# A hybrid decoder trunk on eight cores: attention steps one at a time, or two at a time

### What is the reference?

```python
def sink_attention(q, k, v, dist, mask, sinks):
    s = jnp.einsum('...qkgd,...skd->...kgqs', q, k, preferred_element_type=jnp.float32) * scale
    s = jnp.where(mask, s - slopes * dist.astype(jnp.float32), NEG_INF)
    m = jnp.maximum(s.max(-1, keepdims=True), sink)
    p = jnp.exp(s - m)
    denom = p.sum(-1, keepdims=True) + jnp.exp(sink - m)
    p = (p / denom).astype(v.dtype)
    return jnp.einsum('...kgqs,...skd->...qkgd', p, v)
...
for l in range(DEPTH):
    q, k, v, g_a, b_g, u, g_c = split_projection(xp, w_in[l])    # u = c_gate * h_conv
    o_att = prompt_window_attention(q, k, v, sinks[l])           # 128 queries against 256 keys
    cy, c_state = causal_conv(u, conv_w[l], ...)
    xp = combine(xp, o_att, b_g * cy, g_a, g_c, w_out[l], ln_g[l], ln_b[l])
    # combine: LayerNorm(alpha*x + concat(o_att*silu(g_a), conv*silu(g_c)) @ w_out)
```

### Which lines change?

The steps are put into the list in pairs `g`: the eight transposes of pair `g-1`, then the eight products with V of pair `g-2`, then the four score matmuls of pair `g`, then two pieces of filler, the normalisation of pair `g` (now an item N of its own), and the rest of the filler of this pair. The two steps' scores lie in the two halves of a bank, the transposes of a pair in one bank of 1024 bf16 columns, which ScalarE copies in one instruction. VectorE begins with the bias of a pair when all four score matmuls are done. The filler is spread over the pairs of a chunk; where a pair spans two chunks, the filler of the older chunk stands before it.

```diff
--- before.py
+++ after.py
@@ -125,45 +125,36 @@
     return out
 
 
+def pair(kind, steps, g):
+
+    return [(kind,) + steps[i] + (i,) for i in (2 * g, 2 * g + 1)] if g >= 0 else []
+
+
 def mixed_order(l):
 
-    per_c = NPB - 1 - l
     npc = len(full_pieces(l))
     ncv = len(conv_pieces(l))
     order = [("G", 0, p) for p in range(npc)] + [("Q", 0, p) for p in range(npc)]
     steps = [(c, bi) for c in range(8) for bi in range(l + 1, NPB)]
     n = len(steps)
+    first = [min(g for g in range(n // 2) if c in (steps[2 * g][0], steps[2 * g + 1][0])) for c in range(8)]
     filler = []
-    left = steps_left = 0
-    tail = []
-    for i in range(n + 3):
-        if i < n:
-            c, bi = steps[i]
-            if bi == l + 1:
-                order += filler
-                filler = [("CC", c, p) for p in range(ncv)] + [("CH", c, p) for p in range(ncv)]
-                if c + 1 < 8:
-                    filler += [("G", c + 1, p) for p in range(npc)] + [("Q", c + 1, p) for p in range(npc)]
-                filler += [("CB", c, p) for p in range(npc)] + [("CG", c, p) for p in range(npc)]
-                left = (6 if c + 1 < 8 else 0) + 12
-                steps_left = per_c
-            order.append(("S", c, bi, i))
-        if steps_left > 0:
-            pull = -(-left // steps_left)
-            order += filler[:pull]
-            filler = filler[pull:]
-            left -= pull
-            steps_left -= 1
-        here = order
-        if i >= n:
+    for g in range(n // 2):
+        if g in first:
             order += filler
-            filler = []
-            here = []
-            tail.append(here)
-        if 0 <= i - 2 < n:
-            here.append(("T",) + steps[i - 2] + (i - 2,))
-        if 0 <= i - 3 < n:
-            here.append(("PV",) + steps[i - 3] + (i - 3,))
+        order += pair("T", steps, g - 1) + pair("PV", steps, g - 2) + pair("S", steps, g)
+        if g in first:
+            c = first.index(g)
+            filler = [("CC", c, p) for p in range(ncv)] + [("CH", c, p) for p in range(ncv)]
+            if c + 1 < 8:
+                filler += [("G", c + 1, p) for p in range(npc)] + [("Q", c + 1, p) for p in range(npc)]
+            filler += [("CB", c, p) for p in range(npc)] + [("CG", c, p) for p in range(npc)]
+            slots = (first + [n // 2])[c + 1] - g
+        pull = -(-len(filler) // slots)
+        slots -= 1
+        order += filler[:2] + pair("N", steps, g) + filler[2:pull]
+        filler = filler[pull:]
+    tail = [pair("T", steps, n // 2 - 1) + pair("PV", steps, n // 2 - 2), pair("PV", steps, n // 2 - 1)]
     order += [("UC", 0, 0), ("UC", 1, 0)]
     return order + output_order(l, tail)
 
@@ -359,8 +350,8 @@
         Spf = [sb("Sp%d" % i, [128, 514], F32) for i in range(2)]
         Sp = [t[:, 0:514].rearrange("p (e s) -> p e s", e=2) for t in Spf]
         Pb = [sb("Pb%d" % i, [128, 2, 256], BF16) for i in range(2)]
-        PTsbf = [sb("PTsb%d" % i, [128, 512], BF16) for i in range(2)]
-        PTsb = [t[:, :].rearrange("p (e s q) -> p e s q", e=2, s=2) for t in PTsbf]
+        PTsbf = sb("PTsb", [128, 1024], BF16)
+        PTsb = [PTsbf[:, 512 * i:512 * (i + 1)].rearrange("p (e s q) -> p e s q", e=2, s=2) for i in range(2)]
         qall = sb("qbuf", [128, 2 * MC], BF16)
         qbuf = [qall[:, i * MC:(i + 1) * MC] for i in range(2)]
         st_negm = [sb("negm%d" % i, [128, 2], F32) for i in range(3)]
@@ -486,9 +477,10 @@
                         e.wait_ge(*GR.free[GR.at[l, "Q", c, len(full) - 1]])
                         e.wait_ge("z_sum", 4 * first_block(l))
                         for ee in range(2):
-                            e.wait_ge("biased", 2 * (gs - 1) + ee + 1)
+                            if i % 2 == 0:
+                                e.wait_ge("biased", 2 * (gs - 1) + ee + 1)
                             e.wait_ge("ht_copy", 2 * first_block(l))
-                            h.matmul(ps[4 + ee][:, 0:256],
+                            h.matmul(ps[4 + ee][:, (i % 2) * 256:(i % 2 + 1) * 256],
                                      lhsT=qbuf[c % 2][ee * 64:(ee + 1) * 64, (bi - 1) * 128:bi * 128],
                                      rhs=kT[ee * 64:(ee + 1) * 64, kc2, (bi - 1) * 128:(bi + 1) * 128],
                                      start=True, stop=True).then_inc(sems["scores"], 1)
@@ -497,11 +489,12 @@
                         gs = steps0 + i
                         e.wait_ge("const_dve", 2)
                         e.wait_ge("p_done", 2 * gs + 2)
-                        e.wait_ge("pt_sbuf", gs)
+                        e.wait_ge("pt_sbuf", gs // 2)
                         e.wait_ge("s_pt", 8 * l)
                         for ee in range(2):
                             for sc in range(2):
-                                ins = h.transpose(out=ps6h[:, (ee * 2 + sc) * 128:(ee * 2 + sc + 1) * 128],
+                                o = (i % 2) * 512 + (ee * 2 + sc) * 128
+                                ins = h.transpose(out=ps6h[:, o:o + 128],
                                                   in_=Pb[i % 2][:, ee, sc * 128:(sc + 1) * 128], identity=identb[:, :])
                         ins.then_inc(sems["pt_psum"], 1)
                     elif kind == "PV":
@@ -509,7 +502,7 @@
                         gs = steps0 + i
                         kc2 = c // 4
                         r = i % 2
-                        e.wait_ge("pt_sbuf", gs + 1)
+                        e.wait_ge("pt_sbuf", gs // 2 + 1)
                         e.wait_ge(*GR.free[GR.at[l, "V", NPB - 2, 1]])
                         e.wait_ge("v_new", 4 * l + 2)
                         e.wait_ge("gated", gs - 1 if i >= 2 else steps0)
...
@@ -737,10 +730,11 @@
                     elif kind == "T":
                         _, c, bi, i = item
                         gs = steps0 + i
+                        if i % 2 == 0:
+                            continue
                         e.wait_ge("pt_psum", gs + 1)
-                        e.wait_ge("pv_done", gs - 1 if i >= 2 else steps0)
-                        h.copy(out=PTsb[i % 2][:, :, :, :],
-                               in_=ps6h[:, 0:512].rearrange("p (e s q) -> p e s q", e=2, s=2)).then_inc(sems["pt_sbuf"], 1)
+                        e.wait_ge("pv_done", gs - 1)
+                        h.copy(out=PTsbf[:, :], in_=ps6h[:, 0:1024]).then_inc(sems["pt_sbuf"], 1)
                     elif kind == "LN":
                         _, k, _ = item
                         K = first_block(l) + k
@@ -885,19 +879,6 @@
                 old = SPENT[l]
                 blocks = z_blocks(l)
 
-                def normalise(i):
-
-                    gs = steps0 + i
-                    r = i % 2
-                    e.wait_ge("exp_done", 2 * gs + 2)
-                    h.reciprocal(out=st_rden[r][:, :], in_=st_den[r][:, :]).then_inc(sems["recip"], 1)
-                    e.wait_ge("recip", gs + 1)
-                    e.wait_ge("pt_psum", gs - 1 if gs >= 2 else 0)
-                    for ee in range(2):
-                        h.tensor_scalar(out=Pb[r][:, ee, :], in0=Sp[r][:, ee, 0:256],
-                                        scalar1=st_rden[r][:, ee:ee + 1], scalar2=None,
-                                        op0=ALU.mult).then_inc(sems["p_done"], 1)
-
                 for item in ORDER[l]:
                     kind = item[0]
                     if kind == "S":
@@ -908,18 +889,26 @@
                         e.wait_ge("const_pool", 16 * 2)
                         e.wait_ge("p_done", 2 * (gs - 2) + 2 if gs >= 2 else 0)
                         for ee in range(2):
-                            e.wait_ge("scores", 2 * gs + ee + 1)
+                            e.wait_ge("scores", 2 * (gs + 1 - i % 2) + ee + 1)
                             h.scalar_tensor_tensor(out=Sp[r][:, ee, 0:256], in0=dm[:, tbl, :],
-                                                   scalar=slope(head_of(c, ee)), in1=ps[4 + ee][:, 0:256],
+                                                   scalar=slope(head_of(c, ee)), in1=ps[4 + ee][:, r * 256:(r + 1) * 256],
                                                    op0=ALU.mult, op1=ALU.add).then_inc(sems["biased"], 1)
                         e.wait_ge("sink_col", gs + 1)
                         e.wait_ge("biased", 2 * gs + 2)
                         h.tensor_reduce(out=st_negm[r][:, :], in_=Sp[r][:, :, :], axis=AX.X, op=ALU.max,
                                         negate=True).then_inc(sems["neg_max"], 1)
-                        if i >= 1:
-                            normalise(i - 1)
-                        if i == 8 * (NPB - 1 - l) - 1:
-                            normalise(i)
+                    elif kind == "N":
+                        _, c, bi, i = item
+                        gs = steps0 + i
+                        r = i % 2
+                        e.wait_ge("exp_done", 2 * gs + 2)
+                        h.reciprocal(out=st_rden[r][:, :], in_=st_den[r][:, :]).then_inc(sems["recip"], 1)
```

(8 more changed lines are left out.)

### What does the profiler show before the change?

How to read it: one execution, slowest core, us unless ns; L and a number is a source line. 1 busy time by engine, 2 the same in 40 slices (tenths; PEclk the granted TensorE clock), 3 DMA queues, 4 the chain that set the end, 5 groups by cost and what they waited for, 6 DMA issues and landing times.

```text
span 2836.2 us, 53954 instructions; the slowest of 8 cores (2823.9 to 2836.2 us)
## 1 busy us (share of the span) xinstructions
PE 2696.9 (95%) x18176; PEld 1419.8 (50%) x18176; DVE 1629.7 (57%) x3982; ACT 990.3 (35%) x2750; POOL 151.3 (5%) x286
## 2 busy tenths in 40 slices
PE   5999999999999999999899999999999999999997
PEld 4644444444446555555444655555444644444443
DVE  2255555566782565555578356565667445555568
ACT  1133333343332334333343233433333233333320
POOL 0000000000000000000000000000000000000000
PEclk8999999999999999999999999999999999999999
DMA  7433333335344333433433543444353544444443
GB/s 211 79 53 68 60 54 67 53 53 150 121 129 96 67 60 68 68 54 67 103 129 123 124 74 65 71 75 68 61 164 123 124 77 82 72 84 75 87 133 121
DMA packets 60379, 256.21 MB, mean 90 GB/s; under 512 B 6992, under 2 KB 12560, under 8 KB 47616
## 3 DMA queue, kind: packets, MB, share of 16 engines
q0 software_dynamic: 43680, 145.18, 30.5%
q1 hardware_dynamic: 14976, 101.10, 9.8%
q10 hardware_dynamic: 1456, 6.49, 0.7%
HBM read 356.19 MB, written 45.78 MB: 142 GB/s over the span
## 4 chain that ended last, share of the span: by engine, by line
PE 79%; DVE 10%; issue 4%; DMA 3%; ACT 3%; DVEq 0%; POOL 0%; ACTq 0%; POOLq 0%
PE ps L459 53%; PE ps L567 15%; PE ps L691 3%; PE ps L491 2%; PE ps L520 2%; PE ps L504 2%; DMA sb_wbuf<-win 2%; DVE sb_scr L1068 1%; DVE sb_scr L1072 1%; ACT sb_scr L806 1%; DMA sb_bufA<-ck 1%; DMA sb_bufB<-ck 1%; ACT sb_Sp L734 1%; PE ps L661 1%; PE ps L590 1%
## 5 line engine op out<-in xcount | busy, mean ns | idle before, releaser
L459 PE MATMUL ps<-sb_bufA,sb_wbuf 128*128 128x512 bf16 (+5 forms) x4864 | 916.1, 345 | 18.1 <-DVE sb_bufB L1048 12.2
L459 PE MATMUL ps<-sb_bufB,sb_wbuf 128*128 128x512 bf16 (+7 forms) x4864 | 843.9, 328 | 19.4 <-DVE sb_bufA L1048 19.4
L459 PEld LDWEIGHTS ps<-sb_bufA,sb_wbuf 128*128 128x128 bf16 x4864 | 433.2, 98 | 449.4 <-issue 26.3
L459 PEld LDWEIGHTS ps<-sb_bufB,sb_wbuf 128*128 128x128 bf16 x4864 | 410.0, 98 | 416.2 <-issue 33.8
L734 ACT ACTIVATE sb_Sp<-sb_Sp,sb_negm 128x257 f32<-128x257 f32 x608 | 306.1, 505 | 676.6 <-DVE sb_negm L917 676.6
L912 DVE SCALAR_TENSOR_TENSOR sb_Sp<-sb_dm,ps 128x256 f32<-128x256 bf16 x608 | 227.4, 415 | 57.4 <-PE ps L491 56.3
L742 ACT COPY sb_PTsb<-ps 128x512 bf16<-128x512 bf16 x304 | 176.6, 581 | 213.6 <-PE ps L504 211.9
L1122 POOL DMA_DIRECT2D sb_wbuf<-win x208 | 110.3, 530 | 2395.2 <-PE ps L459 1628.2
L917 DVE TENSOR_REDUCE sb_negm<-sb_Sp 128x2 f32<-128x514 f32 x304 | 209.4, 689 | 41.4 <-ACT sb_Sp L730 12.5
L567 PE MATMUL ps<-sb_wres,sb_bufB 128*128 128x512 bf16 x960 | 226.1, 386 | 7.3 <-DVE sb_bufB L1107 4.4
L897 DVE TENSOR_SCALAR sb_Pb<-sb_Sp,sb_rden 128x256 bf16<-128x256 f32 x608 | 188.3, 352 | 55.0 <-DVE sb_rden L893 52.9
(11 more groups left out here) (173 smaller groups left out, 2258.5 us busy)
## 6 DMA issues: line engine op xcount, KB each, us to landing
sb_wbuf<-win POOLq DMA_DIRECT2D x208, 512.0 KB, 5.3
sb_wres<-wout POOLq DMA_DIRECT2D x48, 512.0 KB, 8.1
xres<-sb_bufA SPq DMA_DIRECT2D x20, 1024.0 KB, 3.9
sb_bufB<-xres SPq DMA_DIRECT2D x18, 1024.0 KB, 4.9
sb_bufA<-xin SPq DMA_DIRECT2D x11, 1024.0 KB, 5.6
xres<-sb_bufB SPq DMA_DIRECT2D x10, 1024.0 KB, 4.4
sb_bufA<-xres SPq DMA_DIRECT2D x9, 1024.0 KB, 5.4
y<-sb_bufB SPq DMA_DIRECT2D x8, 1024.0 KB, 3.9
```

Of the source, the lines that this page charges most:

```text
L459: ins = h.matmul(ps[bank][:, 0:n], lhsT=w[:, kc, :], rhs=hcols(l, kc, s, n), start=(kc == 0), stop=(kc == 15))
```

### What were the times without the change?

| what | value |
|---|---|
| median of 3 runs | 2874.54 us (2838.34 to 2946.68) |
| the profiled execution's own time | 2837.86 us |
| span of its slowest core | 2836.2 us |
| TensorE matmul busy | 2696.9 us, 95% |
| VectorE busy | 1629.7 us, 57% |
| ScalarE busy | 990.3 us, 35% |
| projections, line 459 (two groups of 4864) | 916.1 and 843.9 us |
| transposes, line 504, x1216 | 117.4 us |
| scores, line 491, x608 | 92.1 us |
| bias, line 912, x608 | 415 ns each |
| maximum, line 917, x304 | 689 ns each |
| exponential, line 734, x608 | 505 ns each |
| copy of the transposed step, line 742, x304 | 581 ns each |
| normalisation, line 897, x608 | 352 ns each |

### Faster or slower?

New time over old: 1.040, so slower.

The kernel with the steps in pairs takes 2951.68 and 2955.77 us where the one before takes 2837.55 and 2838.34 us: a ratio of 1.040 (95% interval 1.035 to 1.046). In some executions of either kernel one die runs at a lower granted clock and the time is some per cent longer; those are left out of every comparison here.

What follows compares the result with a forecast made beforehand. TensorE, busy for 95% of the span, was taken as the bound. The sum was 2838 - 49 - 18 + 39 + 44 + 17 - 10 = 2861 us, put at 2850 us, no change; range 2795 to 2895 us.

Steps and rivals of the forecast that it cites:

- the late normalisation: VectorE normalises two steps, some 1.9 us, behind two projections' evictions; if nearly every chunk stalls, another 45 us, 2905 us.
- the waits outside a layer's last chunk: Transposes wait about 2.5 us for the normalisation in 14 chunks of the first two layers, little in others: +39 us.
- the clock that goes with the waits: After about ten more waits, 16 products take 5.31 us instead of 3.63: +17 us, less some 10 from old waits.
- the old waits: TensorE's scores on VectorE's bias (17.5 us), projections on the gate write (19.4 and 12.2): most of 49 us goes.
- small matmuls in pairs: On TensorE, halving changes between matmul kinds saves an estimated 0.06 us in each of 304 steps: -18 us.
- new waits, last chunk of each layer: No next gate and query, perhaps two projections a group: waits of 2.5 to 9 us, +44 us in four layers.

### Why was the prediction wrong?

I forecast 2850 us, no change, from a sum of 2861 us, and said that it would end slower, at 2905 us, if the late normalisation stalled nearly every chunk of all layers. It is 2955.77 us in the profiled execution, and 28 of the 32 chunks have such a wait. The mechanism that I counted against the change, the late normalisation, was right, and it is the main cause of the measured slowdown: **the change put the normalisation of a pair behind two projections' evictions, and so behind the convolution, in VectorE's order, one pair before TensorE needs it. TensorE's transposes then wait 125.1 us for it (nothing before), and its granted clock falls around the waits.** What failed is the price of this mechanism, in two terms, and the relief set against it: the waits outside a layer's last chunk (39 us forecast, 85 measured), the clock that goes with the waits (7 us net forecast, 54 measured), and the old waits, of which I expected 49 us to go and 17 went. With the normalisation put ahead of the filler, nothing else changed, the kernel took 2831 to 2835 us and this wait was 27.8 us. With the late place kept and the transposes one pair later the wait was 1.1 us and the kernel took 2796 us. With the late place alone, in the kernel without pairs, it took 2922 us, 3.1% more than before.

Term by term, for the profiled core, in us:

| term | forecast | measured |
|---|---|---|
| old waits that go (scores, gate writes) | -49 | -17 |
| old wait ahead of the output projection | 0 | -10 |
| small matmuls in pairs | -18 | -45 |
| new waits, last chunk of each layer | +44 | +40 |
| new waits, the other chunks | +39 | +85 |
| lower granted clock, net | +7 | +54 |
| outside the attention stretches | 0 | +11 |

By luck two gains that I had not forecast, 27 us more from pairing and the 10 us ahead of the output projection, made the miss smaller than these prices alone would have made it.

**The lower clock was mis-sized most, with the waits of the other chunks.** I had counted ten waits at 1.7 us each, from one row of the kernel before. The measured size is worked out from the granted clock of the trace, which is 1.00 or 0.50 at any moment. A projection's product of 512 columns starts 216 ns after the one before it at 1.00 and 427 ns at 0.50 (medians of the changed kernel), so about half of the time that TensorE works at 0.50 is lost. In the attention stretches, which run from a layer's first score to its output projection, that is 12.7 us before and 66.7 us after the change, 54 us more; time at 0.50 while TensorE waits costs nothing and is left out. That the waits bring the lower clock is concluded, not tried by itself: with the transposes one pair later, with the normalisation ahead of the filler, with the late place alone and with the change as it stands, the transposes' waits of 1.1, 27.8, 69.6 and 125.1 us go with losses of 21.7, 39, 47 and 66.7 us. The Trainium skill's page "TensorE: Matmul & The Clock Gate" (What's actually happening) says that the throttled state is the default and that activity releases it. The trace agrees: where TensorE stood for 8.88 us, up to 666.1, its granted clock went to 0.50, the lower of its two levels (1.2 and 2.4 GHz), and stayed there for several microseconds of full work. Windows of the changed kernel; columns: stretch, its length, busy time of PE, PEld, DVE, ACT and POOL with the number of instructions, granted clock, DMA share, GB/s:

```profile
660.00:662.00 2.00, 0.00 (x0) 0.00 (x0) 1.69 (x1) 0.13 (x1) 0.00 (x0) 0.50 0.90 166
...
668.80:671.00 2.20, 2.20 (x8) 0.79 (x7) 1.90 (x5) 1.12 (x3) 0.00 (x0) 0.50 0.00 0
```

**The new waits: right in the last chunks, half of it elsewhere.** I expected 44 us in the last chunks, where a pair may have just two projections; the waits there add up to 17.6, 9.2, 9.5 and 4.0 us in the four layers. In the other chunks I expected one wait of 2.5 us in 14 chunks of the first two layers and little in the others; they had 33.3, 28.9, 15.6 and 7.0 us. In the first two layers two or three pairs of every chunk wait, for 0.4 to 5.6 us. One thing that makes a pair's chain longer I had not seen in the diff: the second step's maximum now follows at once on the first step's, but its copy of the sink column stands behind the first step's exponentials on ScalarE, and VectorE waits for it, 144.3 us in all over the span (12.5 before). It is not the main reason that TensorE waits: VectorE waits as long for it, 139.8 us, in the kernel with the transposes one pair later, and 142.7 us in the one with the normalisation ahead of the filler, where the transposes wait 1.1 and 27.8 us.

**The old waits: half of the reason was wrong.** Scores no longer wait for the bias (17.5 us, now none). That projections would no longer wait for gate writes behind the convolution was wrong: 31.6 us before, 32.5 after. The ring has three banks as before, and pairing does not lengthen it; whether that is the reason was not tried.

**Pairing was worth two and a half times what I gave it.** I gave 0.06 us a step, 18 us, as an estimate for which I showed no working. A pair's block of small matmuls takes 1.21 us instead of 1.52, 47 us for 152 pairs. The whole agrees: with the waits and the clock's loss taken off, TensorE's work in the stretches is 1807.4 - 12.7 = 1794.7 us before and 1816.2 - 66.7 = 1749.5 us after, 45 us less. With the transposes one pair later it is 14.5 us less still, 1735.0 us. Most of that comes from the waits too: in 62 of the changed kernel's blocks a wait also stands between the transposes of the two steps, and such a block typically takes 1.37 us at full clock beside its wait, 0.16 us more than an unbroken one, about 10 us in all. With the longer lag 16 more small matmuls of each layer also lie behind the stretches. The matmuls' groups before and after (instructions | busy us, mean ns):

```profile
L504 PE MATMUL ps<-sb_identb,sb_Pb 128*128 128x128 bf16 x1216 | 117.4, 219 | 2.2 <-ACT sb_PTsb L742 2.2
L491 PE MATMUL ps<-sb_kT,sb_qbuf 64*128 64x256 bf16 x608 | 92.1, 279 | 21.3 <-DVE sb_Sp L912 17.5 <-ACT sb_qbuf L852 2.8
L520 PE MATMUL ps<-sb_PTsb,sb_vv 128*64 128x128 bf16 x1216 | 91.9, 231 | 0.0
```

```profile
L497 PE MATMUL ps<-sb_identb,sb_Pb 128*128 128x128 bf16 x1216 | 107.2, 224 | 125.7 <-DVE sb_Pb L909 125.1
L513 PE MATMUL ps<-sb_PTsb,sb_vv 128*64 128x128 bf16 x1216 | 65.6, 232 | 0.0
L483 PE MATMUL ps<-sb_kT,sb_qbuf 64*128 64x256 bf16 x608 | 63.0, 287 | 2.8 <-ACT sb_qbuf L846 2.8
```

The busy time of transposes, products with V and scores fell from 301.4 to 235.8 us for the same instructions, 29.1 us of it in the scores and 26.3 us in the products with V. The three kinds use the array in three shapes (128x128, 128x64, 64x128 in the rows). The Trainium skill's page "TensorEngine Tiling (Array Packing)" (Key Properties) says that a change of tiling mode drains TensorE; the trace agrees in so far as half as many changes saved 0.31 us a pair, but no run here separates the drain from other costs of a change.

**Outside the stretches** 11.4 us came that I had not counted. The output projection's wait for the last row of weights, whose transfer starts when the layer's projections are done, is 14.6 us instead of 0.2: the filler is now spread up to the last pair. With the transposes a pair later it is 1.2 us; in the first layer the transfer is then issued 4.7 us ahead of the output projection, instead of 0.5 us.

### What carries over to other kernels?

When work of several steps is put together on the busiest engine, look first at where the in-order engine that feeds it does the last thing it needs. In this kernel the time between that place and its use, in microseconds of the other engine's work, had to exceed the longest thing that stands ahead of it in the list, a convolution of 7.6 us. A longer pipeline with two more small buffers turned 4.0% slower into 1.4% faster; the same grouping with the item left early gave nothing either way. And a wait of the matrix engine is to be priced with the clock that it loses: here 125 us of new waits came with 54 us more of time lost to the lower clock.

### What did the runs show that I had not expected?

The clock did not fall after every wait of the same length. In the changed kernel TensorE waited 1.97 us before 448.62 and 1.98 us before 591.49; behind the first the granted clock stayed at 1.00, behind the second it was 0.51 and then 0.74 (two rows and three windows of the changed kernel; in a window the granted clock is the third number from the end):

```profile
448.62 0.38 PE L497 MATMUL ps<-sb_identb,sb_Pb 128*128 128x128 bf16 x4 [1.97 <-DVE sb_Pb L909]
...
591.49 0.57 PE L497 MATMUL ps<-sb_identb,sb_Pb 128*128 128x128 bf16 x4 [1.98 <-DVE sb_Pb L909]
```

```profile
450.00:453.00 3.00, 3.00 (x24) 1.68 (x21) 2.84 (x8) 1.74 (x5) 0.00 (x0) 1.00 0.00 0
...
591.50:593.80 2.30, 2.11 (x20) 1.16 (x20) 2.30 (x6) 0.31 (x1) 0.00 (x0) 0.51 0.00 0
593.80:596.00 2.20, 2.20 (x12) 1.15 (x11) 1.86 (x5) 1.12 (x3) 0.00 (x0) 0.74 0.00 0
```

So a price per wait, read from one row as I did, can be nothing or some microseconds, and only the mean over a stretch is to be trusted. In paired order eight products with V (128 columns each) take 406.49 - 406.14 = 0.35 us, 44 ns each, where four took 628.04 - 627.80 = 0.24 us, 60 ns each, in the kernel before. No run separates what makes the difference.
